# Softmax chain of the paged attention drawn apart by one to three slots, and TensorE's steps in it set behind VectorE's

## The chip, the cores and the metric

The kernel runs on one core of a Trainium2 chip. The metric is the device time of one launch in microseconds (us). TensorE (PE) does the matrix products, VectorE (DVE) the reductions and elementwise work, ScalarE (ACT) activations and copies, GpSimd (POOL) issues the gathers, and SyncE (SP) issues the other loads. Each engine runs its own instruction stream in order; semaphores tie the streams together.

## The reference, cut to what matters

One decoder layer for a prompt of 512 tokens and for 8 samples of one token. A sample attends over 2048 cached positions (16 pages of 128) and its own token. The part that the change touches:

```python
def one_seq(args):                       # one of 8 samples
    qi, ckv_i, kpe_i, pages = args
    ckv_all = jnp.concatenate([cache_ckv[pages].reshape(past, D_LATENT), ckv_i], axis=0)
    ...
    k = mla_keys(ckv_all, kpe_all, w_uk, g_k)
    sc = jnp.einsum('qhd,khd->hqk', qi, k).astype(jnp.float32) * scale
    sc = jnp.where(mask[None], sc, -jnp.inf)
    p = jax.nn.softmax(sc, axis=-1).astype(ckv_all.dtype)
    o_lat = jnp.einsum('hqk,kc->qhc', p, ckv_all)
    return jnp.einsum('qhc,chv->qhv', o_lat, w_uv)
```

Beside it runs the expert mixer of the prompt: for each of 512 (token tile, expert slot) pairs a row of `peer_u` is gathered for 128 tokens and multiplied with the hidden state, the result goes through a gelu, and a row of `peer_v` is gathered and added with that weight.

## The kernel before

The function `experts` holds this last stage, about the last 1600 us of the launch. Its clock is the **slot** `x`: every engine's stream is written as a loop over x, and in each slot DVE takes one gathered row of `peer_u` (L2745), one of `peer_v` (L2648) and one part of the search for the next experts (`search`). ACT turns four dot products at a time into weights (gelu, L2470); DVE multiplies them by the gate (L2758) two slots later. So DVE may be at most about two slots ahead of ACT.

The 128 pages of the samples are laid over the same slots, one every 2.94 slots (`page_slot`). For page g, PE transposes it (`turn`, L2233 and, for pairs, L2237) one page ahead, ACT copies the transposed page (L2445), PE multiplies it with the keys' weights in three banks in three slots (`page_bank`, L2258, with L2255 for the rotary part), and ACT sums the squares (L2459).

When a sample's 16 pages are through, its softmax runs as a **chain** of short steps, each placed a number of slots behind `end[q]`, which is 5 slots after the sample's last page. The function `ending(x, behind)` names the samples whose step lies in slot x. The steps with their lines, engines and slots before the change:

- L2667 DVE 0, L2500 ACT 1 (root), L2671 to L2675 DVE 3 (scores, and the maximum of each row)
- L2286 PE 4 (turns the maxima), L2678 and L2679 DVE 6 (maximum of each head, on a diagonal), L2289 PE 6 (spreads it), L2682 DVE 8 (subtracts it), L2503 ACT 8 (exp)
- L2685 DVE 10 (sum of each row), L2292 PE 10 (sum over rows), L2688 DVE 12 (reciprocal)
- L2298 and L2299 PE 12 (**the weighing**: 17 products of the probabilities with the 16 pages and the new token; semaphore `weighed`), L2506 ACT 13 (copy), L2303 PE 16 (turn), L2692 DVE 19 (scale)

The pages lie in a ring of 24 (`NPG`). SP loads pages 8 to 127 in order in `load_page` (L2080 to L2082); page g of 24 and above waits until the sample that used its place has been weighed:

```python
if g >= NPG:
    sp.wait_ge(weighed, (g - NPG) // NT + 1)
```

So 16 loads follow each weighing of samples 0 to 6, the first of them page 24 + 16q. PE's `turn(g)` waits on a semaphore shared by four pages of the ring, hence until that page and the next three, 4 x (256 + 32) KB, have all landed. `turn(24 + 16q)` stands in PE's stream at slot end[q] + 18, ahead of a bank of the page before. A PE step of the chain waits in PE's stream for what it needs, and holds up all pages behind it.

Of the kernel before, what the change touches and what calls it, by code (L numbers as in the profile page):

```python
# [28 lines left out]
TS = 8  # L29
# [1839 lines left out]
def experts(nc, A, K, L, parts, shared, D_, outs):  # L1869


    with ExitStack() as ctx:
# [131 lines left out]
        end = [page_slot[(q + 1) * NT - 1] + PAGE_LAG for q in range(TS)]  # L2004
        ending = lambda x, behind: [q for q in range(TS) if end[q] + behind == x]
        TAIL = end[-1] + 20
# [155 lines left out]
        def _(pe):  # L2162
# [118 lines left out]
            for x in range(XEND):  # L2281
                if x == page_slot[0] - 2:
                    turn(0)
                for q in ending(x, 4):
                    pe.wait_ge(topped, q + 1)
                    pe.transpose(psO[0:H, 0:P], top[:, :], K["ident"][:, :]).then_inc(top_turned, 1)  # L2286
                for q in ending(x, 6):
                    pe.wait_ge(diag8_made, q + 1)
                    pe.matmul(psO[:, 128:128 + H], K["ones"][0:H, :], diag8[:, :], start=True, stop=True).then_inc(top_spread, 1)  # L2289
                for q in ending(x, 10):  # L2290
                    pe.wait_ge(sums_made, q + 1)
                    pe.matmul(psO[:, 0:H], K["ones"][:, :], part_sum[:, :], start=True, stop=True).then_inc(sums_spread, 1)  # L2292
                for q in ending(x, 12):
                    pe.wait_ge(exped_p, q + 1)
                    pe.wait_ge(shared, q + 1)
                    for t in range(NT):
                        to = psO[32 * (t % 4):32 * (t % 4) + 32, :]
                        pe.matmul(to, s[:, t, :], page_rows(ring(q * NT + t)), start=(t < 4), stop=(t >= NT - 4 and t % 4 != 0), skip_group_check=True)  # L2298
                    pe.matmul(psO[0:32, :], s[0:TS, NT, :], L["ckv_new"][:, :], start=False, stop=True, skip_group_check=True).then_inc(weighed, 1)  # L2299
                for q in ending(x, 16):  # L2300
                    pe.wait_ge(o_copied, q + 1)
                    for k in range(KL):
                        last = pe.matmul(psO[:, k * H:(k + 1) * H], o_raw[:, k * P:(k + 1) * P], sel[:, :], start=True, stop=True)  # L2303
                    last.then_inc(o_turned, 1)
# [88 lines left out]
        def _(act):  # L2393
# [72 lines left out]
            for x in range(XEND):  # L2466
# [23 lines left out]
                if x in page_at:  # L2490
# [3 lines left out]
                    if g % NT == 1 and 2 <= g // NT + 1 < TS:  # L2494
                        b = g // NT + 1
                        act.wait_ge(keyed, 3 * NT * (b - 1))
                        act.activation(wx[:, :, 0:QW] if b % 2 == 0 else wx[:, :, WX - QW:WX], L["q_lat"][:, :, b, :], ACT.Copy).then_inc(q_set, 1)
                for q in ending(x, 1):
                    act.wait_ge(meaned, q + 1)
                    act.activation(rstd[:, :, :], rstd[:, :, :], ACT.Sqrt, scale=1.0 / DQK, bias=K["eps"][:, :]).then_inc(rooted, 1)  # L2500
                for q in ending(x, 8):
                    act.wait_ge(lowered, q + 1)
                    act.activation(s[:, :, 0:H], s[:, :, 0:H], ACT.Exp, scale=SCALE).then_inc(exped_p, 1)  # L2503
                for q in ending(x, 13):
                    act.wait_ge(weighed, q + 1)
                    act.activation(o_raw[:, :], psO, ACT.Copy).then_inc(o_copied, 1)  # L2506
# [67 lines left out]
        def _(dve):  # L2574
# [82 lines left out]
            for x in range(XEND):  # L2657
                for i, p in parts_at(x):
                    search(i, p)
                for t in range(1, TT):  # L2660
                    if t >= 2 and x == RESIDUAL_AT[t]:
                        residual(t)
                    if x == NORM_AT[t]:
                        norm(t)
                for q in ending(x, 0):
                    dve.wait_ge(drained, 3 * NT * (q + 1))
                    dve.tensor_tensor(rstd[:, :, :], ss[:, q % 2], kss[:, q % 2].unsqueeze(2).to_broadcast([P, NT, H]), ALU.add).then_inc(meaned, 1)  # L2667
                    then(dve.tensor_tensor(latent(q), latent(q), turned_part(q), ALU.add))
                for q in ending(x, 3):
                    dve.wait_ge(rooted, q + 1)  # L2670
# [4 lines left out]
                    dve.tensor_reduce(top[:, :], s[:, :, 0:H].rearrange("p t h -> p h t"), X, ALU.max).then_inc(topped, 1)  # L2675
                for q in ending(x, 6):
                    dve.wait_ge(top_turned, q + 1)
                    then(dve.tensor_reduce(top_row[:, :], psO[0:H, 0:P], X, ALU.max))  # L2678
                    dve.tensor_scalar(diag8[:, :], K["ident"][0:H, 0:H], top_row[:, :], None, ALU.mult).then_inc(diag8_made, 1)  # L2679
                for q in ending(x, 8):  # L2680
                    dve.wait_ge(top_spread, q + 1)
                    dve.tensor_tensor(s[:, :, 0:H], s[:, :, 0:H], psO[:, 128:128 + H].unsqueeze(1).to_broadcast([P, NT + 1, H]), ALU.subtract).then_inc(lowered, 1)  # L2682
                for q in ending(x, 10):
                    dve.wait_ge(exped_p, q + 1)
                    dve.tensor_reduce(part_sum[:, :], s[:, :, 0:H].rearrange("p t h -> p h t"), X, ALU.add).then_inc(sums_made, 1)  # L2685
                for q in ending(x, 12):
                    dve.wait_ge(sums_spread, q + 1)
                    dve.reciprocal(share[:, :], psO[:, 0:H]).then_inc(shared, 1)  # L2688
                for q in ending(x, 19):
                    dve.wait_ge(o_turned, q + 1)  # L2690
# [212 lines left out]
```

## Time and profile before

| | us |
|---|---|
| median of 3 runs | 2788.58 |
| lowest, highest | 2781.38, 2794.58 |
| the profiled execution | 2792.53 |
| its span | 2790.8 |

The profiled execution took 1.7 us more than its span and lies 3.95 us above the median. The chains of samples 0 to 7 begin at 1395, 1561, 1722, 1882, 2035, 2194, 2352 and 2508 us of the span. In the rows a wait stands in square brackets: how long the engine was idle ahead of the instruction, and who ended it. "issue" means that the profile shows nothing that the engine waited for, and "remote" a semaphore whose sender the profile doesn't name. Ends of matrix products are modelled.

### The profile page before, as it was taken

To read this page: it belongs to the slowest core of one execution; us is meant where nothing else is said; L and a number is where in the kernel's file an instruction comes from. 1 tells how busy PE (TensorE), PEld (TensorE's weight loads), DVE (VectorE), ACT (ScalarE), POOL (GpSimd) and SP (SyncE) were. 2 spreads that over 40 slices of the span, in tenths; PEclk is the share of its full clock that TensorE was granted. 3 is DMA by queue.
4 is the path that set the end of the run, shared out by engine and by line. 5 is a ranking of instruction groups with operands and counts; after the bars stand their busy time and mean duration, and the time that the engine had idled before them with its cause. 6 is when DMAs were issued, how large, how long until landed. Compare 5 with 4: busy or idle time off the path is not lost.

```text
span 2790.8 us, 36382 instructions
## 1 busy us (share of the span) xinstructions
PE 2265.5 (81%) x11497; PEld 1599.6 (57%) x11497; DVE 2148.8 (77%) x4141; ACT 895.5 (32%) x3506; POOL 1332.6 (48%) x1209
## 2 busy tenths in 40 slices
PE   5999999979989895868878898898889888973242
PEld 3999998864468652445545555465556555542020
DVE  3765788975652269878878888789898889889777
ACT  3431103332430021124443444344444534440110
POOL 1222231130011127666666566676676666667565
PEclk8999999999999997989988999899999999985566
DMA  6325876570066579999889798989999899999997
GB/s 196 100 75 157 227 224 159 130 224 18 1 180 201 189 282 385 393 395 338 307 323 382 269 382 324 363 324 347 387 334 369 296 390 360 356 362 366 400 339 276
DMA packets 385725, 776.48 MB, mean 278 GB/s; under 512 B 50473, under 2 KB 200058, under 8 KB 385497
## 3 DMA queue, kind: packets, MB, share of 16 engines
q0 software_dynamic: 154704, 562.94, 54.2%
q1 hardware_dynamic: 209498, 186.53, 21.8%
q10 hardware_dynamic: 21332, 24.70, 2.8%
q8 instruction: 92, 1.51, 0.2%
q14 instruction: 99, 0.81, 0.1%
HBM read 744.85 MB, written 29.37 MB: 277 GB/s over the span
## 4 chain that ended last, share of the span: by engine, by line
PE 30%; another core or an unknown queue 14%; issue 7%; DVE 6%; DMA 4%; SPq 3%; ACT 2%; POOL 0%; POOLq 0%; DVEq 0%; ACTq 0%
PE mix_pair L2258 20%; PE mix_pair L2201 3%; DVE mix_pair L2648 3%; PE mix_pair L2169 2%; DVE mix_u L2745 2%; DMA all_shared<-in_peer_keys 2%; ACT mix_pair L2459 1%; PE mix_pair L2233 1%; DMA mix_u<-in_peer_u,mix_ids 1%; SPq L2082 1%; SPq L2081 1%; SPq L2080 1%; PE mix_pair L2208 1%; PE mix_pair L2328 0%
## 5 line engine op out<-in xcount | busy, mean ns | idle before, releaser
L2258 PE MATMUL mix_pair<-pag_wx,pag_ckvT 128*128 128x384 f32 (+3 forms) x3072 | 997.6, 480 | 108.6 <-issue 61.7
L2258 PEld LDWEIGHTS mix_pair<-pag_wx,pag_ckvT 128*128 128x128 f32 x3072 | 601.4, 201 | 436.4 <-issue 149.4
L2159 POOL DMA_INDIRECT mix_v<-in_peer_v,mix_ids x512 | 635.7, 1242 | 338.7 <-issue 173.8
L2648 DVE SCALAR_TENSOR_TENSOR mix_pair<-mix_v,mix_coef,mix_pair 128x1024 f32<-128x1024 f32 x508 | 652.0, 1284 | 1.2 <-DMA mix_v<-in_peer_v,mix_ids 0.9
L2152 POOL DMA_INDIRECT mix_u<-in_peer_u,mix_ids x512 | 507.8, 992 | 302.8 <-issue 152.4
L2745 DVE CUSTOM_DVE_ANT_0 mix_u<-mix_u,mix_h 128x1024 f32<-128x1024 f32 x512 | 620.8, 1212 | 17.5 <-DMA mix_u<-in_peer_u,mix_ids 13.0
L2459 ACT ACTIVATE mix_pair<-mix_pair 128x128 f32<-128x128 f32 x1024 | 270.6, 264 | 524.8 <-PE mix_pair L2258 237.8
L373 PE MATMUL inp_ps<-inp_h_hi,inp_w_hi 128*128 128x260 f32 x1168 | 340.4, 291 | 17.7 <-DVE inp_w_lo L367 9.8
L375 PE MATMUL inp_ps<-inp_h_hi,inp_w_lo 128*128 128x260 f32 x1168 | 333.9, 286 | 0.0
L374 PE MATMUL inp_ps<-inp_h_lo,inp_w_hi 128*128 128x260 f32 x1168 | 333.3, 285 | 0.0
L407 POOL CAST inp_w_hi<-inp_w 128x1024 fp32r<-128x1024 f32 x73 | 92.6, 1268 | 377.0 <-DMA inp_w<-in_w_in 317.5
L373 PEld LDWEIGHTS inp_ps<-inp_h_hi,inp_w_hi 128*128 128x128 f32 x1168 | 224.5, 192 | 22.4 <-issue 20.7
L374 PEld LDWEIGHTS inp_ps<-inp_h_lo,inp_w_hi 128*128 128x128 f32 x1168 | 224.2, 192 | 1.0 <-issue 1.0
L375 PEld LDWEIGHTS inp_ps<-inp_h_hi,inp_w_lo 128*128 128x128 f32 x1168 | 224.1, 192 | 0.0
L2459 ACT ACTIVATION_READ_ACCUMULATOR mix_pair<-mix_pair 128x1 f32 x1024 | 192.6, 188 | 0.0
L407 POOL CAST mrg_w_hi<-mrg_w 128x1024 fp32r<-128x1024 f32 x24 | 29.1, 1211 | 293.8 <-DMA mrg_w<-in_w_br_a 257.0
L2758 DVE TENSOR_TENSOR mix_coef<-mix_coef,mix_gate 128x4 f32<-128x4 f32 x128 | 20.4, 159 | 176.2 <-ACT mix_coef L2470 166.1
L2445 ACT ACTIVATE pag_ckvT<-mix_pair 128x512 f32<-128x512 f32 x128 | 75.6, 590 | 163.4 <-remote 125.7
L367 DVE TENSOR_TENSOR inp_w_lo<-inp_w,inp_w_hi 128x1024 fp32r<-128x1024 f32 x73 | 90.7, 1245 | 40.6 <-POOL inp_w_hi L407 40.2
L2201 PE MATMUL mix_pair<-chs_h2T,chs_wq 128*128 128x512 f32 (+2 forms) x352 | 114.0, 482 | 0.9 <-ACT chs_h2T L2428 0.6
L2470 ACT ACTIVATE mix_coef<-mix_dots 128x4 f32<-128x4 f32 x128 | 26.0, 203 | 216.4 <-DVE mix_dots L2745 203.7
L2201 PEld LDWEIGHTS mix_pair<-chs_h2T,chs_wq 128*128 128x128 f32 x352 | 59.8, 193 | 50.4 <-issue 38.4
(541 smaller groups left out, 3221.4 us busy)
## 6 DMA issues: line engine op xcount, KB each, us to landing
inp_w<-in_w_in SPq DMA_DIRECT2D x72, 512.0 KB, 4.3
pag_ckv<-in_cache_ckv SPq DMA_DIRECT2D x80, 256.0 KB
mrg_w_ada<-in_w_ada SPq DMA_DIRECT2D x16, 1024.0 KB, 8.5
all_shared<-in_cache_ckv SPq DMA_DIRECT2D x48, 256.0 KB
chs_wq<-in_peer_wq SPq DMA_DIRECT2D x11, 1024.0 KB
keep_proj<-stp_out ACTq DMA_DIRECT2D x32, 260.0 KB, 4.0
stp_st<-in_state_ssm POOLq DMA_DIRECT2D x8, 1024.0 KB
out_ssm_s<-stp_st POOLq DMA_DIRECT2D x8, 1024.0 KB
```

The source lines that it names most:

```text
L367: dve.tensor_tensor(lo, x, hi.bitcast(F32), ALU.subtract).then_inc(lo_made, 1)
L373: pe.matmul(out, w_hi, x_hi, start=first, stop=False)
L374: pe.matmul(out, w_hi, x_lo, start=False, stop=False)
L375: return pe.matmul(out, w_lo, x_hi, start=False, stop=last)
L407: pool.tensor_copy(self.hi[:, c % 4], self.w[:, c % 2]).then_inc(self.rounded, 1)
L2152: pool.indirect_dma_start(u[:, x % UR, :], None, u_rows, bass.IndirectOffsetOnAxis(at, 0)).then_inc(u_in[x % UR], 16)
L2159: pool.indirect_dma_start(v[:, y % VR, :], None, v_rows, bass.IndirectOffsetOnAxis(at, 0)).then_inc(v_in[y % VR], 16)
L2201: last = pe.matmul(bank[2 + side][:, 0:w], wq[:, n % 2, k, side * P:(side + 1) * P], h2T[:, k, cols], start=(k == 0), stop=(k == KD - 1))
L2258: last = pe.matmul(to, ckvT[:, g % 2, k, :], wx[:, k, lo:hi], start=(k == 0), stop=(k == KL - 1))
L2459: last = act.activation(psN[j][:, at:at + NOPE], psN[j][:, at:at + NOPE], ACT.Square, accum_out=ss[:, b % 2, t, h:h + 1])
L2648: dve.scalar_tensor_tensor(acc, v[:, r, :], c, acc, ALU.mult, ALU.add).then_inc(v_used[r], 1)
L2745: dve.tensor_tensor_reduce(u[:, r, :], u[:, r, :], h2[:, t % 2, :], 1.0, 0.0, ALU.mult, ALU.add, dots[:, t % 2, slot:slot + 1]).then_inc(u ...
```

## The change

Only the slots of the chain's steps change. `ending` gets a third argument, the distance for the last sample (q = 7), which keeps the old one; samples 0 to 6 use the new. No instruction's shape or operands change. The short diff, without the lines whose numbers stay (DVE 0 and 3, ACT 1):

```diff
-        ending = lambda x, behind: [q for q in range(TS) if end[q] + behind == x]
+        ending = lambda x, behind, last: [q for q in range(TS) if end[q] + (behind if q < TS - 1 else last) == x]
...
-                for q in ending(x, 4):
+                for q in ending(x, 5, 4):
                     pe.wait_ge(topped, q + 1)
...
-                for q in ending(x, 6):
+                for q in ending(x, 8, 6):
                     pe.wait_ge(diag8_made, q + 1)
...
-                for q in ending(x, 10):
+                for q in ending(x, 13, 10):
                     pe.wait_ge(sums_made, q + 1)
...
-                for q in ending(x, 12):
+                for q in ending(x, 15, 12):
                     pe.wait_ge(exped_p, q + 1)
                     pe.wait_ge(shared, q + 1)
...
-                for q in ending(x, 16):
+                for q in ending(x, 18, 16):
                     pe.wait_ge(o_copied, q + 1)
...
-                for q in ending(x, 8):
+                for q in ending(x, 10, 8):
                     act.wait_ge(lowered, q + 1)
...
-                for q in ending(x, 13):
+                for q in ending(x, 16, 13):
                     act.wait_ge(weighed, q + 1)
...
-                for q in ending(x, 6):
+                for q in ending(x, 7, 6):
                     dve.wait_ge(top_turned, q + 1)
...
-                for q in ending(x, 8):
+                for q in ending(x, 10, 8):
                     dve.wait_ge(top_spread, q + 1)
...
-                for q in ending(x, 10):
+                for q in ending(x, 12, 10):
                     dve.wait_ge(exped_p, q + 1)
...
-                for q in ending(x, 12):
+                for q in ending(x, 15, 12):
                     dve.wait_ge(sums_spread, q + 1)
...
-                for q in ending(x, 19):
+                for q in ending(x, 21, 19):
                     dve.wait_ge(o_turned, q + 1)
```

Counted in slots, PE's step stood in the same slot as the DVE step that feeds it in three places (6/6, 10/10, 12/12) and one slot behind in one (3/4). Now it stands two behind (3/5), one behind (7/8 and 12/13) and in the same slot (15/15).

PE's stream in the first sample, from the end of the weighing (L2299) to the turn of page 24 (the last L2233 row). `pag_wx,pag_ckvT` are the page banks, `mix_o_raw` the turn of the sample's result. Before:

```order
L2299 MATMUL mix_pair<-all_ckv_new,mix_s 32x512
L2233 MATMUL mix_pair<-all_ident,pag_ckv 128x128 x4
L2237 MATMUL mix_pair<-all_ident,pag_kpe 128x128
L2258 MATMUL mix_pair<-pag_wx,pag_ckvT 128x384 x8
L2258 MATMUL mix_pair<-pag_wx,pag_ckvT 128x264 x4
L2233 MATMUL mix_pair<-all_ident,pag_ckv 128x128 x4
L2258 MATMUL mix_pair<-pag_wx,pag_ckvT 128x384 x4
L2303 MATMUL mix_pair<-mix_sel,mix_o_raw 128x8 x4
L2258 MATMUL mix_pair<-pag_wx,pag_ckvT 128x384 x4
L2255 MATMUL mix_pair<-mix_q_pair,pag_kpeT 128x16
L2258 MATMUL mix_pair<-pag_wx,pag_ckvT 128x264 x4
L2233 MATMUL mix_pair<-all_ident,all_shared 128x128 x4
```

Two pages' banks lay between the weighing and the turn of page 24. The same stretch of PE's stream with the change:

```order
L2299 MATMUL mix_pair<-all_ckv_new,mix_s 32x512
L2233 MATMUL mix_pair<-all_ident,pag_ckv 128x128 x4
L2258 MATMUL mix_pair<-pag_wx,pag_ckvT 128x384 x8
L2255 MATMUL mix_pair<-mix_q_pair,pag_kpeT 128x16
L2258 MATMUL mix_pair<-pag_wx,pag_ckvT 128x264 x4
L2303 MATMUL mix_pair<-mix_sel,mix_o_raw 128x8 x4
L2233 MATMUL mix_pair<-all_ident,all_shared 128x128 x4
```

One page's banks lie between them now; the other page has moved ahead of the weighing.

DVE's stream in the first sample, the stretch that ends with the reciprocal of the sums (L2688, `mix_share`), which the weighing waits for. Before:

```order
L2758 TENSOR_TENSOR mix_coef<-mix_coef,mix_gate 128x4
L2648 SCALAR_TENSOR_TENSOR mix_pair<-mix_v,mix_coef,mix_pair 128x1024
L1830 MAX mix_v<-mix_s 128x8
L1831 MAX mix_v<-mix_s 128x8
L2745 ISA mix_u,mix_dots<-mix_u,mix_h 128x1024
L2745 ISA mix_dots 128x1
L2648 SCALAR_TENSOR_TENSOR mix_pair<-mix_v,mix_coef,mix_pair 128x1024
L1833 MAX_INDEX mix_at<-mix_v,mix_s 128x8
L1834 MAX_INDEX mix_at<-mix_v,mix_s 128x8
L2688 RECIPROCAL mix_share<-mix_pair 128x8
```

With the change, the stretch that ends with it:

```order
L1840 MAX mix_best<-mix_cand 128x8
L2745 ISA mix_u,mix_dots<-mix_u,mix_h 128x1024
L2745 ISA mix_dots 128x1
L2758 TENSOR_TENSOR mix_coef<-mix_coef,mix_gate 128x4
L2648 SCALAR_TENSOR_TENSOR mix_pair<-mix_v,mix_coef,mix_pair 128x1024
L1842 MAX_INDEX mix_j<-mix_best,mix_cand 128x8
L1843 MATCH_REPLACE mix_cand<-mix_best,mix_cand 128x256
L2688 RECIPROCAL mix_share<-mix_pair 128x8
```

DVE's reciprocal comes three slots later in its stream; it stood behind part 3 of the search (L1833, L1834) and stands behind part 6 (L1842, L1843).

## Rows read from the trace of the kernel before

**Rows 1.** The page: engine, busy us (share of the span) xinstructions.

```profile
PE 2265.5 (81%) x11497; PEld 1599.6 (57%) x11497; DVE 2148.8 (77%) x4141; ACT 895.5 (32%) x3506; POOL 1332.6 (48%) x1209
```

**Rows 2.** Busy time by stretch: us, then PE, PEld, DVE, ACT, POOL; clock, DMA.

```profile
1400.00:2500.00 1100.00, 952.00 (x3582) 610.96 (x3580) 947.94 (x1880) 481.41 (x2475) 730.85 (x656) 0.93 0.94 348
```

**Rows 3.** Groups by line, 1400 to 2500 us: busy us, mean ns | idle before.

```profile
L2648 DVE SCALAR_TENSOR_TENSOR mix_pair<-mix_v,mix_coef,mix_pair 128x1024 f32<-128x1024 f32 x324 | 415.8, 1283 | 0.3 <-issue 0.3
...
L2470 ACT ACT_TABLE_LOAD x31 | 39.8, 1283 | 0.5
```

**Rows 4.** DVE's waits, 1400 to 2500 us: us in total, times, longest.

```profile
DVE mix_coef L2758 <- ACT mix_coef L2470: 101.5, 19, 9.5
```

**Rows 5.** PE's waits, 1400 to 2500 us.

```profile
PE mix_pair L2258 <- issue: 45.2, 20, 9.8
PE mix_pair L2258 <- ACT mix_pair L2459: 31.6, 13, 5.5
PE mix_pair L2289 <- DVE mix_diag L2679: 14.9, 6, 4.2
...
PE mix_pair L2233 <- DMA pag_kpe<-in_cache_kpe: 5.6, 2, 4.2
...
PE mix_pair L2298 <- issue: 2.9, 4, 1.2
PE mix_pair L2292 <- issue: 1.5, 2, 1.1
```

**Rows 6.** Timeline, sample 1: start us, us, engine, line, operation [idle before].

```profile
1589.73 0.59 PE L2289 MATMUL mix_pair<-mix_diag,all_ones 8*128 8x8 f32 x2 [2.43 <-DVE mix_diag L2679]
...
1608.33 0.20 DVE L2688 RECIPROCAL mix_share<-mix_pair 128x8 f32<-128x8 f32 x1
1608.71 1.92 PE L2298 MATMUL mix_pair<-pag_ckv,mix_s 128*32 128x512 f32 x16
```

**Rows 7.** Timeline, sample 0, from the weighing to the turn of page 24.

```profile
1439.81 1.92 PE L2298 MATMUL mix_pair<-all_shared,mix_s 128*32 128x512 f32 x16
...
1453.69 0.00 SPq L2081 DMA_DIRECT2D all_shared<-in_cache_ckv  x1
...
1455.19 0.60 ACT L2445 ACTIVATE pag_ckvT<-mix_pair 128x512 f32<-128x512 f32 x1 [12.46 <-remote]
...
1463.28 0.33 SPq L2082 DMA_DIRECT2D pag_kpe<-in_cache_kpe  x1
...
1464.53 0.16 DVE L2758 TENSOR_TENSOR mix_coef<-mix_coef,mix_gate 128x4 f32<-128x4 f32 x1 [7.10 <-ACT mix_coef L2470]
...
1472.48 0.60 PE L2233 MATMUL mix_pair<-all_ident,all_shared 128*128 128x128 f32 x4
```

**Rows 8.** Timeline, samples 3 and 5: weighing, fourth page's issue, turn of its group.

```profile
1922.25 1.92 PE L2298 MATMUL mix_pair<-all_shared,mix_s 128*32 128x512 f32 x16 [0.60 <-issue]
...
1935.80 0.33 SPq L2082 DMA_DIRECT2D pag_kpe<-in_cache_kpe  x1
...
1948.00 0.66 PE L2233 MATMUL mix_pair<-all_ident,all_shared 128*128 128x128 f32 x4 [1.37 <-DMA pag_kpe<-in_cache_kpe]
...
2232.62 3.64 PE L2298 MATMUL mix_pair<-pag_ckv,mix_s 128*32 128x512 f32 x32 [0.89 <-issue]
...
2257.33 0.69 SPq L2082 DMA_DIRECT2D pag_kpe<-in_cache_kpe  x1
...
2268.49 0.88 PE L2233 MATMUL mix_pair<-all_ident,pag_ckv 128*128 128x128 f32 x4 [4.23 <-DMA pag_kpe<-in_cache_kpe]
```

**Rows 9.** Timeline, sample 6: waits of ACT and DVE behind the weighing.

```profile
2404.74 0.60 ACT L2445 ACTIVATE pag_ckvT<-mix_pair 128x512 f32<-128x512 f32 x1 [13.32 <-remote]
...
2408.52 0.16 DVE L2758 TENSOR_TENSOR mix_coef<-mix_coef,mix_gate 128x4 f32<-128x4 f32 x1 [6.24 <-ACT mix_coef L2470]
```

**Rows 10.** DMA queues, 1440 to 1475 us: packets, MB, share of 16 engines.

```profile
q0 software_dynamic: 2600, 9.46, 74.0%
q1 hardware_dynamic: 2215, 2.34, 19.7%
```

More of the change, by code:

```diff
@@ L2497, in _ @@
                         act.activation(wx[:, :, 0:QW] if b % 2 == 0 else wx[:, :, WX - QW:WX], L["q_lat"][:, :, b, :], ACT.Copy).then_inc(q_set, 1)
-                for q in ending(x, 1):
+                for q in ending(x, 1, 1):
                     act.wait_ge(meaned, q + 1)
                     act.activation(rstd[:, :, :], rstd[:, :, :], ACT.Sqrt, scale=1.0 / DQK, bias=K["eps"][:, :]).then_inc(rooted, 1)
-                for q in ending(x, 8):
+                for q in ending(x, 10, 8):
                     act.wait_ge(lowered, q + 1)
                     act.activation(s[:, :, 0:H], s[:, :, 0:H], ACT.Exp, scale=SCALE).then_inc(exped_p, 1)
-                for q in ending(x, 13):
+                for q in ending(x, 16, 13):
                     act.wait_ge(weighed, q + 1)
@@ L2664, in _ @@
                         norm(t)
-                for q in ending(x, 0):
+                for q in ending(x, 0, 0):
                     dve.wait_ge(drained, 3 * NT * (q + 1))
@@ L2668, in _ @@
                     then(dve.tensor_tensor(latent(q), latent(q), turned_part(q), ALU.add))
-                for q in ending(x, 3):
+                for q in ending(x, 3, 3):
                     dve.wait_ge(rooted, q + 1)
```

## The prediction

> **What bounds the kernel now.** I read the page first [rows 1]: PE and DVE both busy about four fifths of the span, neither saturated. The change acts only while samples 0 to 6 are in work, so I read the stretch from 1400 to 2500 us on its own [rows 2]: of 1100 us PE is busy 952 and DVE 948. The two are equally loaded and each is idle about 150 us, so what counts is how they are tied. There are 324 slots in the stretch (one L2648 each) [rows 3]: DVE works 948 / 324 = 2.93 us in a slot, PE 952 / 324 x 2.94 = 8.6 us for a page, and a slot lasts 1100 / 324 = 3.40 us.
>
> Then the waits. DVE waits 101.5 us of its 152 for ACT's gelu [rows 4], which is the sign that DVE has come two slots ahead of ACT, and ACT in turn is held by the pages. PE waits 14.9 us for DVE's diagonal in samples 0 to 6, and 2.9 and 1.5 us at the weighing and the sums [rows 5], 19.3 us together: in the chain PE is the one that is ahead. Behind the chain it is the other way round. Sample 0 shows the pattern [rows 7]: the weighing starts at 1439.81, ACT gets its next page only at 1455.19 after 12.46 us idle, and DVE then waits 7.10 us for the gelu at 1464.53. All seven samples have these waits of ACT at the first page copy behind the weighing: 12.46, 4.48, 11.76, 6.75, 11.07, 11.17 and 13.32 us, the first and last in [rows 7, 9], together 71.0. DVE waits 46.0 us in about the 30 us behind them (7.10 in sample 0 and 6.24 in sample 6 are shown). So **the end of a chain is bound by PE and the pages, its middle by DVE**.
>
> One more row decides the case. `turn` of the first page that must be reloaded waits for DMA in two samples, 5.6 us together [rows 5], at 1948.00 and 2268.49 [rows 8]. The reload begins only when the weighing is done, so this slack is already used up twice.
>
> **The change part by part.**
>
> *PE's steps behind DVE's (5, 8, 13).* No instruction is added. PE reaches its step a slot or two after DVE has done its own, 2.9 us or more of lead against a mean diagonal wait of 14.9 / 6 = 2.5 us, so the waits at L2289 and L2292 go, about 16 us. What is late next is the weighing: it stays in the same slot as DVE's reciprocal (15/15, was 12/12), and PE must wait there until DVE gets to it. In sample 1 PE starts it 0.18 us after the reciprocal ends [rows 6], though it had lost 2.43 us at the diagonal. What PE no longer waits at slot 8 it will wait at slot 15, since DVE sets the pace in the chain's middle and does not get faster. The gain is between 0 and the 19.3 us of all three waits; I take 2 us, near the low end, because the row shows PE on time at the weighing in spite of the wait.
>
> *DVE's and ACT's steps later.* DVE does the same work in other slots: 0. ACT's exp moves among the gelus, and four more table loads stand in its stream (109 for 105), 4 x 1.28 us [rows 3] on an engine busy 481 of 1100 us [rows 2]: 0, at most 5 us where ACT is late. DVE's last step keeps its distance of three slots from PE's turn of the result (18/21, was 16/19): 0. The chain ends at 21 slots, far from the next at 47: no buffer is in use twice.
>
> *The weighing three slots later.* This is the main term. SP's stream is unchanged, but its 16 loads per sample start from `weighed`, and PE's `turn(24 + 16q)` keeps its slot, end + 18. The distance from weighing to turn falls from six slots to three, one page of banks instead of two. The time for three slots is 3 x 2.93 = 8.8 us by the engines' work, 10.2 us by the clock. The time from weighing to landing stays: SP issues the fourth page at 1463.28 in sample 0, 23.5 us after the weighing's start, and PE turns at 1472.48 [rows 7]; samples 3 and 5 took 1948.00 - 1922.25 = 25.8 and 2268.49 - 2232.62 = 35.9 us to the landing itself [rows 8]. With the change PE gets to the turn about 8.8 us sooner after the weighing than before.
>
> So PE waits for the pages in every sample, 8.8 us less the slack it had. Samples 3 and 5 had none. For the other five no row has the landing. It lies between the last issue and the turn; the gap is 9.2 us in sample 0 [rows 7], while the two measured landings took 1948.00 - 1935.80 = 12.2 and 11.2 us after theirs [rows 8]. The slack is therefore between 0 and 9; I take 2.5, near 0, as the gap is already shorter than either measured landing. The added wait of PE is 2 x 8.8 + 5 x 6.3 = 49 us, between 18 (all slack large) and 71 (none, 10.2 us each).
>
> How much of it reaches the end? Nothing absorbs it on ACT, which needs the turned page before it can go on to the gelu. DVE is two slots ahead at most. The nearest rows are the waits behind the weighings before: 71.0 us of ACT became 46.0 us of DVE, 0.65. I take 0.65 x 49 = 32 us, bounds 0.65 x 18 = 12 and 0.65 x 71 = 46.
>
> *Sum.* +32 - 2 = +30 us. The profiled execution would go from 2792.5 to about 2822.5; against the median of the runs, 3.95 us below it, 2788.6 + 30 = **2818.6 us**, with 2798 to 2835 as this case's own range.
>
> **The Trainium skill.** DMA: Bandwidth & Descriptors, section Two cost components, gives a transfer about 2.0 us fixed plus its bytes over 436 GB/s; an estimate from that page for the four pages, 1.18 MB, is 4.7 us. The same page (Issuing engines are not separate DMA queues) says that transfers from all engines share the 16 DMA engines and interleave. The trace sides with the second here: the gathers' queue takes 74.0% of the engines and the queue of the page loads 19.7% [rows 10], and the measured landings took 11.2 and 12.2 us after the last issue. If the first rule held alone the reload would be in time, and the sum would be near 0.
>
> **Rivals.**
>
> *Pages in time* (no change). The pages of samples 0, 1, 2, 4 and 6 land well ahead of their turns, and gathers, which stop when DVE stops, free the DMA engines for them. Then only samples 3 and 5 pay, 17.6 us on PE, of which DVE, not at its two-slot limit, feels perhaps a third: +6 - 2, 2793 us, within 2775 and 2802. For: ACT's idle times say that DVE and the gathers stop just there. Against: the gap of 9.2 us from last issue to turn, and a turn that comes 8.8 us sooner.
>
> *The waits at the diagonal were real* (faster). PE's time lost at L2289 and L2292 delays the pages behind them, and through ACT's gelu DVE. With them gone PE enters the weighing ahead, and ACT's 71 us behind the weighings shrink. It decides if PE is late at the weighing, not waiting for `shared`, and if the reload is hidden too. All 19.3 us come back: 2769 us, 2763 to 2774. For: the waits are there in all seven samples. Against: PE starts the weighing within 0.2 us of the reciprocal in sample 1 [rows 6] and waits for it elsewhere [rows 5], so it was not late.
>
> *It doesn't do what it says.* PE's waits move to the weighing and nothing goes: part of the forecast, whose gain term is 2 us.
>
> **How the numbers follow.** Chances: the forecast 0.58, pages in time 0.23, diagonal waits real 0.19. About 0.5%, 14 us, is what a measurement of this kernel can tell from no change, so the bounds are 2774.6 and 2802.5. The forecast's low end reaches a little under 2802.5, so slower 0.56, same 0.26, faster 0.18. The range that leaves out two in ten runs from 2771 (half of the faster case) to 2836.
>
> **What the profile would show.** Right: L2289 and L2292 no longer wait for DVE in samples 0 to 6, the weighing waits for `mix_share` instead; L2233 waits for the DMA of `pag_kpe` in most of the seven samples, some 4 to 9 us each and 49 us in total (5.6 before); DVE's wait for the gelu grows from 101.5 to about 130 us; the seven starts of the chain lie about 155 to 165 us apart as now, or 4 us more. Wrong: if L2233's waits for DMA stay under 15 us, the reload term is mis-sized; if they grow and DVE's do not, the factor 0.65 is; if the weighing does not wait for the reciprocal and the time falls, the second rival holds. Samples 7 and the stretch behind 2500 us must look the same, only shifted.

## The result, and the profile after

The changed kernel took 2820.4 us (median of 10 runs, 2807.47 to 2833.79) against 2790.8 us of the kernel before beside it (10 runs, 2781.38 to 2809.06): a ratio of 1.0101, 95% interval 1.0073 to 1.0128, so 20 to 36 us slower and 28 us in the middle. The forecast was 2818.6 us. In a later set of runs the same pair gave 1.0054 (1.0026 to 1.0081), 7 to 23 us and 15 in the middle; by the medians alone it is 20.5 us (2814.73 against 2794.18). The two intervals overlap in a thin strip only; I take "slower by 15 to 28 us" for the size. The profiled execution took 2810.65 us, its span is 2809.0 us: 18.1 us more than the profiled execution before.

The profile's page has the same number of instructions on PE and DVE. In the chain of work that ended last, PE's share fell from 30% to 18% and that of "another core or an unknown queue" rose from 14% to 25%: more of the way to the end leads over releases for which the trace names no engine; which ones they are it doesn't show. Page of the changed kernel, busy times and the chain's shares:

```profile
PE 2255.0 (80%) x11497; PEld 1592.0 (57%) x11497; DVE 2152.1 (77%) x4141; ACT 899.3 (32%) x3510; POOL 1333.1 (47%) x1209
...
another core or an unknown queue 25%; PE 18%; issue 6%; SPq 5%; DVE 5%; DMA 4%; ACT 1%; POOL 1%; POOLq 0%; DVEq 0%; ACTq 0%
```

The stretch of samples 0 to 6 (columns as in [rows 2]) has every engine doing less in the same 1100 us: PE 925.8 against 952.0, DVE 922.2 against 947.9.

```profile
1400.00:2500.00 1100.00, 925.80 (x3516) 594.26 (x3515) 922.21 (x1838) 473.82 (x2426) 714.39 (x637) 0.92 0.93 339
```

PE's waits in it (line waited for: us in total, times, longest), which answer to [rows 5]; the stretch is taken to 2520 us, since sample 6 ends later now:

```profile
PE mix_pair L2233 <- DMA pag_kpe<-in_cache_kpe: 60.8, 7, 15.5
PE mix_pair L2258 <- issue: 26.9, 22, 4.0
PE mix_pair L2303 <- ACT mix_o_raw L2506: 17.3, 6, 5.8
PE mix_pair L2298 <- issue: 15.3, 4, 4.2
PE mix_pair L2258 <- ACT mix_raw L2463: 14.7, 6, 6.1
PE mix_pair L2298 <- DVE mix_share L2688: 11.0, 3, 4.4
...
PE mix_pair L2258 <- ACT mix_pair L2459: 5.8, 4, 4.1
PE mix_pair L2292 <- DVE mix_part_sum L2685: 4.3, 4, 2.7
...
PE mix_pair L2289 <- DVE mix_diag L2679: 0.6, 1, 0.6
```

Read it from the top. PE's wait for the page's DMA stood at 5.6 us in two samples; it is 60.8 us in all seven. The handshakes, as I call PE's waits for DVE at L2289 and L2292, have not both gone: L2289 fell from 14.9 us to 0.6, but L2292 rose: its largest row from 1.5 to 4.3 us, its two rows together from 2.4 to 5.2. The weighing waits in all seven samples, 11.0 + 15.3 = 26.3 us, against 2.9 before. New, and in no sentence of the forecast, is L2303: PE's turn of the result waits 17.3 us for ACT's copy. And the waits at the page banks, which were the largest before, shrank: L2258 stood at 45.2 + 31.6 us in its two largest rows and has 26.9 + 14.7 + 5.8 in three now; with L2255 and all smaller rows it is 101.0 against 65.8 us. DVE's wait for the gelu, which answers to [rows 4]:

```profile
DVE mix_coef L2758 <- ACT mix_coef L2470: 136.9, 25, 14.8
```

Sample 5 is the worst one. Timeline (start us, us, engine, line, operation, idle before):

```profile
2256.05 0.18 DVE L2688 RECIPROCAL mix_share<-mix_pair 128x8 f32<-128x8 f32 x1
...
2256.38 4.05 PE L2298 MATMUL mix_pair<-pag_ckv,mix_s 128*32 128x512 f32 x20 [3.98 <-issue]
...
2268.93 0.60 ACT L2445 ACTIVATE pag_ckvT<-mix_pair 128x512 f32<-128x512 f32 x1 [14.97 <-remote]
...
2275.61 0.59 ACT L2506 ACTIVATE mix_o_raw<-mix_pair 128x512 f32<-128x512 f32 x1
...
2276.26 1.87 PE L2303 MATMUL mix_pair<-mix_sel,mix_o_raw 128*128 128x8 f32 x8 [5.82 <-ACT mix_o_raw L2506]
...
2276.91 0.33 SPq L2082 DMA_DIRECT2D pag_kpe<-in_cache_kpe  x1
...
2293.64 1.12 PE L2233 MATMUL mix_pair<-all_ident,pag_ckv 128*128 128x128 f32 x4 [15.51 <-DMA pag_kpe<-in_cache_kpe]
...
2294.80 0.60 ACT L2445 ACTIVATE pag_ckvT<-mix_pair 128x512 f32<-128x512 f32 x1 [17.09 <-PE mix_pair L2233]
```

The share is ready at 2256.05 and PE, which had waited for it, weighs at once. ACT gets its next page only at 2268.93, after 14.97 us idle, and the result behind it; PE waits 5.82 us for that copy, turns the result, and stands before the page until 2293.64. Weighing to landing took 2293.64 - 2256.38 = 37.3 us, and before the change 35.9 [rows 8]. Sample 3 took 24.8 (25.8 before):

```profile
1936.25 3.26 PE L2298 MATMUL mix_pair<-all_shared,mix_s 128*32 128x512 f32 x16 [4.44 <-DVE mix_share L2688]
...
1950.84 0.70 SPq L2082 DMA_DIRECT2D pag_kpe<-in_cache_kpe  x1
...
1961.04 1.12 PE L2233 MATMUL mix_pair<-all_ident,all_shared 128*128 128x128 f32 x4 [10.30 <-DMA pag_kpe<-in_cache_kpe]
```

So in these two samples the reload is as long as it was and only PE comes sooner. In sample 3 PE stood ready 14.5 us after the weighing's start (1961.04 - 10.30 - 1936.25), before the change 24.4 (1948.00 - 1.37 - 1922.25). Two more samples can be compared with a second trace of the kernel before (experiment 9 below), in which PE waited for the page in samples 0 and 2 as well: 22.4 and 27.3 us from the weighing to the landing there, 22.0 and 27.3 in the changed kernel (22.2 and 24.0 in its second trace).

The weighing itself became longer too, which no term of the forecast has. The same 32 products in sample 5 take 3.64 us before [rows 8] and 5.3 us now. Busy time by stretch, the weighing of sample 5 before and with the change; the last three columns are TensorE's granted clock (1.00 is 2.4 GHz, 0.50 is 1.2), the share of the DMA engines and GB/s:

```profile
2232.62:2236.20 3.58, 3.58 (x33) 1.10 (x33) 3.58 (x7) 0.00 (x0) 2.67 (x4) 1.00 0.91 317
```

```profile
2256.38:2261.70 5.32, 5.32 (x33) 1.59 (x34) 5.32 (x13) 0.00 (x0) 4.41 (x4) 0.68 1.03 406
```

PE had just waited 3.98 us for the share, against 0.89 before, and part of the weighing ran at the lower clock. All weighings together (L2298) are 45.3 us of PE against 31.9. It is not a loss in total: with fewer long waits ahead of them the banks (L2258) take 971.6 us against 997.6, and PE's busy time of the launch went down from 2265.5 to 2255.0 us. So in sum the clock cost PE no time. That each of the seven weighings ends some 1.7 us later, and its reload with it, can't be a large cost either: experiment 4 has 42.8 us of weighing and is no slower than the kernel before.

### The profile page after: what moved, and what is told of

Read it like the earlier page. It is cut to its first block, busy times and chain, and to the rows that moved or that the text cites. A ratio compares the mean times of both kernels' runs of the same rounds, so it can differ in the third digit from the quotient of the medians.

```text
span 2809.0 us, 36386 instructions
## 1 busy us (share of the span) xinstructions
PE 2255.0 (80%) x11497; PEld 1592.0 (57%) x11497; DVE 2152.1 (77%) x4141; ACT 899.3 (32%) x3510; POOL 1333.1 (47%) x1209
## 4 chain that ended last, share of the span: by engine, by line
another core or an unknown queue 25%; PE 18%; issue 6%; SPq 5%; DVE 5%; DMA 4%; ACT 1%; POOL 1%; POOLq 0%; DVEq 0%; ACTq 0%
PE mix_pair L2258 9%; PE mix_pair L2201 3%; DVE mix_pair L2648 2%; PE mix_pair L2169 2%; SPq L2082 2%; SPq L2081 2%; DMA all_shared<-in_peer_keys 1%; DVE mix_u L2745 1%; SPq L2080 1%; DMA mix_u<-in_peer_u,mix_ids 1%; PE mix_pair L2328 1%; PE mix_pair L2233 1%; DMA chs_wq<-in_peer_wq 1%; DMA pag_kpe<-in_cache_kpe 1%
## 5 line engine op out<-in xcount | busy, mean ns | idle before, releaser
L2258 PE MATMUL mix_pair<-pag_wx,pag_ckvT 128*128 128x384 f32 (+3 forms) x3072 | 971.6, 471 | 57.8 <-issue 29.1
L2159 POOL DMA_INDIRECT mix_v<-in_peer_v,mix_ids x512 | 648.9, 1267 | 358.5 <-DVE mix_pair L2648 187.1
L2258 PEld LDWEIGHTS mix_pair<-pag_wx,pag_ckvT 128*128 128x128 f32 x3072 | 590.3, 197 | 373.2 <-issue 95.2
L2152 POOL DMA_INDIRECT mix_u<-in_peer_u,mix_ids x512 | 496.5, 970 | 292.2 <-issue 150.7
L2459 ACT ACTIVATE mix_pair<-mix_pair 128x128 f32<-128x128 f32 x1024 | 270.5, 264 | 460.2 <-PE mix_pair L2258 208.9
L2459 ACT ACTIVATION_READ_ACCUMULATOR mix_pair<-mix_pair 128x1 f32 x1024 | 192.6, 188 | 0.0
```

Of the source, the lines that this page charges most:

```text
L2152: pool.indirect_dma_start(u[:, x % UR, :], None, u_rows, bass.IndirectOffsetOnAxis(at, 0)).then_inc(u_in[x % UR], 16)
L2159: pool.indirect_dma_start(v[:, y % VR, :], None, v_rows, bass.IndirectOffsetOnAxis(at, 0)).then_inc(v_in[y % VR], 16)
L2258: last = pe.matmul(to, ckvT[:, g % 2, k, :], wx[:, k, lo:hi], start=(k == 0), stop=(k == KL - 1))
L2459: last = act.activation(psN[j][:, at:at + NOPE], psN[j][:, at:at + NOPE], ACT.Square, accum_out=ss[:, b % 2, t, h:h + 1])
```

## The experiments

All ratios are to the kernel before on the same chip in the same set of runs, with 95% intervals; 0.1% is 2.8 us. Experiments 1 to 4 ran on one chip, 5 to 12 on another in two sets. The kernel before took 2767.4 us in the first set, 2771.1 and 2794.2 in the other two, so only ratios can be compared from set to set; the changed kernel ran beside 9, 11 and 12 alone. Each view of waits is from one execution, and its sums vary: the page wait of the kernel before is 5.6 us in one trace and 16.3 in another. In the diffs, a call `ending(x, n, m)` puts a step in slot n behind the sample's end for samples 0 to 6 and in slot m for the last, as in the change. PE's waits are from its view of waits, with samples 0 to 6 in the stretch.

**1. The handshakes alone.** Kernel before, PE's two products one slot behind DVE.

```diff
-                for q in ending(x, 6):          # PE, diag8_made
+                for q in ending(x, 7, 6):
-                for q in ending(x, 10):         # PE, sums_made
+                for q in ending(x, 11, 10):
```

> The kernel before, with only PE's two products drawn one slot behind VectorE's steps for samples 0 to 6: the maximum's spread (L2289) in slot 7, the sums' (L2292) in slot 11. The weighing and all behind it stay where they were. My theory (the handshake waits are exchanged for others): L2289 and L2292 wait for nothing, DVE's L2682 and L2688 may wait instead, and the time is within 5 us of the kernel before (0 to -5). The rival (the two waits, 19.3 us of PE, are real time): 10 to 19 us faster.

Measured: 0.9986 (0.9957 to 1.0015), 4 us faster with 0 well inside. The interval ends at 12 us faster, so that of the rival's 10 to 19 us only the edge is left. Of the waits at L2289 and L2292 about 2 us are left in samples 0 to 6, and what PE saved it waits for the share at the weighing instead, 15.4 + 7.0 us:

```profile
PE mix_pair L2233 <- DMA pag_kpe<-in_cache_kpe: 15.9, 4, 7.7
PE mix_pair L2298 <- DVE mix_share L2688: 15.4, 5, 4.2
...
PE mix_pair L2298 <- issue: 7.0, 2, 3.8
```

**2 and 3. The weighing alone, three and five slots later.** Kernel before; the chain ahead of the weighing is untouched.

```diff
-                for q in ending(x, 12):         # PE weighs
+                for q in ending(x, 15, 12):     # 3: (x, 17, 12)
-                for q in ending(x, 13):         # ACT copies the result
+                for q in ending(x, 16, 13):     # 3: (x, 18, 13)
-                for q in ending(x, 16):         # PE turns it
+                for q in ending(x, 19, 16):     # 3: (x, 21, 16)
-                for q in ending(x, 19):         # DVE's last step
+                for q in ending(x, 22, 19):     # 3: (x, 24, 19)
```

> The kernel before, with only the weighing and what follows it three slots later for samples 0 to 6 (weighing slot 15, ScalarE's copy 16, turn of the result 19, DVE's product 22); maximum, exponential, sums and share stay in their slots. My theory (page loads that start at the weighing are late for the turns): PE's wait for pages at L2233 rises from 5.6 us (2 waits) to 45 to 60 us (7 waits), and the time by 25 to 35 us. The rival (loads are in time, the chain's own new waits cost the time): L2233 stays below 15 us and the time within 8 us of the kernel before.

> As the run with the weighing three slots later, but five later (weighing slot 17, copy 18, turn 21, product 24), one slot ahead of the turn of the first page that its loads bring. My theory: two slots of some 3 us less for each of seven samples, all of it into the wait since no slack is left at three: L2233 waits 85 to 105 us and the time is 30 to 42 us above that of three slots later (55 to 75 above the kernel before). The rival: the wait for pages is covered by other engines' lateness, and the step from three to five costs under 15 us.

Measured: 1.0128 (1.0086 to 1.0169), +35 us, and 1.0276 (1.0228 to 1.0324), +76 us. The later weighing without the rest makes the kernel slower by at least what the whole change did, with the handshakes still there (16.0 us). PE's page waits, of three slots and of five:

```profile
PE mix_pair L2233 <- DMA pag_kpe<-in_cache_kpe: 85.7, 7, 21.9
...
PE mix_pair L2289 <- DVE mix_diag L2679: 16.0, 6, 4.1
```

```profile
PE mix_pair L2233 <- DMA pag_kpe<-in_cache_kpe: 127.8, 7, 24.5
```

Both waits are larger than expected (60 and 105 were the upper ends), and the 76 us lie just above the 75. The step from three to five slots adds 42.1 us of wait. By the ratios it adds 41 us of time, by the medians 36, and the two traced executions, in which the waits were read, are only 21.6 us apart (2836.42 - 2814.85). So half of the added wait at least is time there, and perhaps all of it. From none to three slots it is less than half, 85.7 us of wait for 35 us of time. I come back to that below.

The two edits move more than the weighing. PE's turn of the result (slots 19 and 21) now stands behind the turn of the reloaded page (slot 18) in PE's stream, where the kernel before (16) and the changed kernel (18) have it ahead. So PE's page wait also holds up the result and DVE's last step with it: in experiment 2 DVE waits 58.4 us for L2303 at L2692, and 84.0 for the gelu. A part of the 35 us can be due to this; it wasn't separated.

**4. The changed kernel, pages waited for by two.** A semaphore for every two pages; loads, their order and all steps as in the changed kernel.

```diff
-        page_in = [S(f"page_in{r}") for r in range(NPG // 4)]
+        page_in = [S(f"page_in{r}") for r in range(NPG // 2)]
...
-                pe.wait_ge(page_in[r // 4], 128 * (g // NPG + 1))
+                pe.wait_ge(page_in[r // 2], 64 * (g // NPG + 1))
```

> The changed kernel, with one semaphore for every two pages in place of every four, so that the turn of a page waits for two pages' loads and not for four. The page loads, their order and all steps are as in the changed kernel. SyncE issues a page each 2.4 us or so (L2081 1453.69 to L2082 1463.28 for four), so the first turn's page wait falls by about 4.8 us for each of seven samples: L2233 from 60.8 us to about 27 us, the time by 20 to 30 us, to within 8 us of the kernel before. The rival (the added time is the chain's own, ScalarE's copy in front of L2303 and the weighing's wait for the share, 43 us of PE together): the time stays within 8 us of the changed kernel.

Measured: 0.9974 (0.9947 to 1.0001), 7 us faster than the kernel before, and by the ratios 0.8 to 1.3% faster than the changed kernel. No changed kernel ran beside it, but the interval lies wholly below both intervals of the changed kernel. One edit that touches nothing but the wait for the pages takes the cost of the change away: the chain's drawn-apart steps and the weighing's wait for the share (10.5 + 10.4 us) are still there, and they cost nothing that can be measured. PE's waits for the page are less than half, not gone, and the wait at L2303 fell with them, from 17.3 to 8.1 us.

```profile
PE mix_pair L2233 <- DMA pag_kpe<-in_cache_kpe: 23.9, 5, 13.2
...
PE mix_pair L2298 <- DVE mix_share L2688: 10.5, 4, 4.4
```

**5 and 6. The same edit in the kernel before, and with the handshakes.** 5 is the kernel before with 4's diff; 6 has 1's diff too.

> The kernel before with one semaphore for every two pages instead of four, nothing else. Its page waits at L2233 were 5.6 us in all, so that there is little to save: 0 to 6 us faster than the kernel before. The rival (waiting for four pages costs more than the page waits show, as a general brake): 10 us or more faster.

> The kernel before with both edits: PE's spread of the maximum and of the sums one slot behind VectorE (slots 7 and 11), and pages waited for by two. The one edit gave 0.9986, the other is expected to give 0 to 6 us; together 2 to 10 us faster than the kernel before. The rival (drawing apart helps only with room behind it, as in the changed kernel with pairs, 0.9974): no better than 4 us.

Measured: 0.9989 (0.9961 to 1.0017) and 0.9991 (0.9958 to 1.0024). No wait for the page's DMA is left in either, and neither differs from the kernel before. So the edit of 4 is no measurable gain by itself; it helped only in the kernel with the late weighing. In 5 the handshakes at L2289 are as before (16.8 us, 7 times).

**7. The changed kernel, result's turn one slot later,** to see what the new wait at L2303 is worth.

```diff
-                for q in ending(x, 18, 16):     # PE turns the result
+                for q in ending(x, 19, 16):
-                for q in ending(x, 21, 19):     # DVE's last step
+                for q in ending(x, 22, 19):
```

> The changed kernel with PE's turn of the result (L2303) in slot 19 instead of 18 and VectorE's product in 22 instead of 21, so that it stands three slots behind ScalarE's copy, as before the change. In the changed kernel L2303 waited 17.3 us for the copy, six times, right ahead of or around the wait for the page. My theory: PE loses that wait but the page wait (60.8 us) takes it over, since the page comes when it comes: L2303 near 0, L2233 65 to 78 us, time within 6 us of the changed kernel (1.008 to 1.012 of the kernel before). The rival (the copy's wait is real time on PE): 10 to 17 us faster than the changed kernel (1.004 to 1.006 of the kernel before).

Measured: 1.0085 (1.0053 to 1.0117), between the changed kernel's own two results. L2303 no longer waits for the copy, and the page wait is 92.9 us, more than expected:

```profile
PE mix_pair L2233 <- DMA pag_kpe<-in_cache_kpe: 92.9, 7, 20.1
```

In the changed kernel the copy's wait stands ahead of the page's and is taken out of it: 60.8 + 17.3 = 78.1 us in the first trace, 62.5 + 13.5 = 76.0 in the second. But the edit does one thing more than it should, the same as in 2 and 3: in slot 19 the turn of the result stands behind the turn of the reloaded page, and DVE's last step then waits for it in every sample:

```profile
DVE all_o_lat L2692 <- PE mix_pair L2303: 75.9, 7, 21.5
```

A gain from the copy and a loss from this can cancel, so what the wait at L2303 is worth stays open. As no changed kernel ran beside this one, a few us either way can't be told from nothing.

**8. The changed kernel, `w_uv` loaded later,** ahead of page 110 and no longer ahead of page 104, the first that sample 5's weighing sets free.

```diff
-                if g == PAGES - 24:
+                if g == PAGES - 18:
```

> The changed kernel with the load of w_uv ahead of page 110 instead of page 104 in SyncE's list, so that sample 5's freed slots are filled with pages first. In the changed kernel sample 5's page wait was 15.5 us against 5.6 to 11.5 for the others. My theory: that wait falls to 6 to 11 us, the time by 2 to 8 us against the changed kernel (1.007 to 1.009 of the kernel before). The rival (w_uv's load shares the DMA engines' bytes wherever it stands, and is only late elsewhere): no change.

Measured: 1.0046 (1.0017 to 1.0076). Against 1.0101 that would be a gain of 15 us, against 1.0054 one of 2: for the time this is inconclusive. Sample 5's wait did what was expected. It was 15.51 us, and 18.14 in the changed kernel's second trace; here it is 9.24. With pages by two the same edit takes it from 13.18 us (experiment 4) to 0.98 (11, below). The seven samples' waits together did not fall: they are 65.1 us (46.1 in five, and 9.83 and 9.14 in two where the trace names no releaser), with 13.68 in sample 0.

**9 to 12. Before, after and two candidates on one chip.** 9 and 10 are the two kernels again. 11 is the changed kernel with 4's and 8's diffs. 12 is the kernel before with 1's, 4's and 8's diffs and the weighing in slot 13 (copy 14, turn of the result 18, last step 21), so that no step of PE shares a slot with the DVE step that it needs, and the page keeps five slots.

> The kernel before, on the chip of the runs beside it, so that its trace can be laid beside theirs: by every theory 1.000, with the handshake waits at L2289 and L2292 near 19 us and page waits at L2233 of 0 to 10 us.

> The changed kernel, on the same chip: by every theory 1.007 to 1.013 of the kernel before. By my theory its page waits at L2233 between 1400 and 2500 us are 55 to 95 us here too (60.8 us in its first trace, 92.9 us in the run with the result's turn in slot 19, on another chip).

> The changed kernel with pages waited for by two and w_uv's load ahead of page 110. The one alone gave 0.9974 of the kernel before, the other 1.0046 where the changed kernel has 1.0101. My theory (both work on the page wait, of which pairs leave 24 us, 13.2 us of it in one turn, sample 5's by its size): page waits fall to 8 to 15 us and the time to 0.993 to 0.997. The rival (after pairs the path runs over VectorE, and page waits no longer count): 0.997 to 0.999, though the page waits fall.

> The kernel before with PE's spread and sums one slot behind (7 and 11), the weighing one slot later (13, copy 14, turn of the result 18, product 21), pages waited for by two, and w_uv ahead of page 110. Here no step of PE stands in the slot of the VectorE step that it needs, and the page keeps five slots. PE's added waits in the chain should be near 0 (L2289, L2292, L2298 under 6 us in all, L2233 under 6 us). If these waits are time on the path: 0.990 to 0.995. If VectorE has taken over as the bound: 0.997 to 1.000, as the other versions without page waits.

Measured: 1.0007 (0.9984 to 1.0029) for the kernel before against itself, 1.0054 (1.0026 to 1.0081) for the changed kernel, a little below the 1.007 that was expected at least, 0.9985 (0.9956 to 1.0014) for 11, 0.9978 (0.9948 to 1.0008) for 12. The page waits fell as expected in both (sample 5's from 18.14 to 0.98 us in 11), but the two times came out at the rival's end. PE's waits, 1400 to 2500 us, of 9, 10, 11 and 12 in turn:

```profile
PE mix_pair L2258 <- issue: 39.1, 19, 6.8
PE mix_pair L2258 <- ACT mix_pair L2459: 38.7, 14, 8.1
PE mix_pair L2255 <- issue: 16.5, 4, 9.4
PE mix_pair L2233 <- DMA pag_kpe<-in_cache_kpe: 16.3, 4, 6.5
PE mix_pair L2289 <- DVE mix_diag L2679: 12.3, 6, 4.2
```

```profile
PE mix_pair L2233 <- DMA pag_kpe<-in_cache_kpe: 62.5, 7, 18.1
PE mix_pair L2258 <- issue: 38.3, 17, 6.8
PE mix_pair L2298 <- issue: 20.4, 6, 4.0
PE mix_pair L2303 <- ACT mix_o_raw L2506: 13.5, 3, 5.5
PE mix_pair L2258 <- ACT mix_pair L2459: 11.9, 5, 4.0
```

```profile
PE mix_pair L2258 <- issue: 40.8, 14, 6.9
PE mix_pair L2303 <- ACT mix_o_raw L2506: 25.0, 4, 9.1
PE mix_pair L2233 <- DMA pag_kpe<-in_cache_kpe: 14.5, 5, 6.2
PE mix_pair L2298 <- issue: 14.4, 4, 4.0
PE mix_pair L2258 <- ACT mix_pair L2459: 13.7, 6, 4.7
```

```profile
PE mix_pair L2258 <- issue: 70.2, 23, 8.5
PE mix_pair L2258 <- ACT mix_pair L2459: 35.3, 14, 7.6
PE mix_pair L2255 <- ACT mix_raw L2463: 16.6, 8, 4.7
...
PE mix_pair L2233 <- DMA pag_kpe<-in_cache_kpe: 3.0, 1, 3.0
...
PE mix_pair L2292 <- DVE mix_part_sum L2685: 1.7, 2, 1.1
PE mix_pair L2289 <- DVE mix_diag L2679: 1.5, 2, 1.0
```

In sums over all rows of these views (us; the chain is L2289, L2292, L2298 and L2303, the banks L2255 and L2258):

| kernel | page's DMA | chain | banks | span |
|---|---|---|---|---|
| 9, before | 16.3 | 19.3 | 101.6 | 2793.0 |
| 10, changed | 62.5 | 46.2 | 66.9 | 2813.5 |
| 11 | 14.5 | 57.8 | 79.4 | 2797.7 |
| 12 | 3.0 | 7.9 | 134.4 | 2790.9 |

Kernel 12 takes away 24.7 us of page and chain waits and its span is 2.1 us shorter; 32.8 us appear at the banks. Kernel 11 has 38.5 us more in the chain than the kernel before and is not measurably slower, beside a changed kernel that is. So PE has some 100 us of waits at the banks, where it needs the page that ACT has copied and a bank that ACT's L2459 and L2463 have emptied (46.0 of the 101.6 us are put down to these two, the rest to "issue"), and waits that come ahead of these largely take their place. That the added page waits of the changed kernel go beyond what the banks can cover is my reading of these sums; it was not tested by itself.

## Why the prediction was right, point by point

**Sign and size.** +30 us were forecast, +28 and +15 measured. The second pair is half of the forecast by the ratio and two thirds by the medians. That the forecast came within 2 us of the first median is therefore partly luck. The first and last start of the chain (traces of 9 and 10) are 1113.0 us apart before and 1133.7 changed, 20.7 us more (L2667: duration ns min/median/max, first and last start us):

```profile
L2667 DVE TENSOR_TENSOR mix_rstd<-mix_ss,mix_kss x8: 264/288/357, 1397.6 to 2510.6; 128x128 f32<-128x128 f32 x8
```

```profile
L2667 DVE TENSOR_TENSOR mix_rstd<-mix_ss,mix_kss x8: 266/274/293, 1396.0 to 2529.7; 128x128 f32<-128x128 f32 x8
```

**The handshakes' gain, 2 us.** Right. Done alone the edit gives 4 us, with an interval of 12 faster to 4 slower, and the waits moved to the weighing, 22.4 us there. The rival that all 19.3 us of them were real time (0.19) is refuted by experiment 1, whose interval ends at 12 us, and in 12, where hardly any wait stands in their place, the interval ends at 14.5 us. The forecast's argument was PE on time at the weighing in spite of its wait; one of the rows that it leans on reads "issue" and not `mix_share` [rows 5], so that it shows no wait for the share. The views of 9 to 12 suggest a broader reason: what PE waits in the chain largely comes out of its waits at the banks.

**DVE's and ACT's steps, 0.** Right as far as experiments 4 and 11 show: they keep them all and cost nothing. Its working missed one wait. The turn of the result came one slot nearer to ACT's copy (16 to 18, was 13 to 16), and PE waits 17.3 us there. It was priced nowhere; experiment 11 has 25.0 us of it and is no slower than the kernel before, while experiment 7 can't price it.

**The page waits, 49 us.** Nearly right in size: 60.8 - 5.6 = 55.2 added, 20.2 of it in samples 3 and 5 (17.6 forecast) and 35.0 in the other five (31.5). The two steps under it hold where they can be measured. The reload keeps its length (37.3 and 24.8 us in samples 5 and 3 against 35.9 and 25.8), and PE stands ready 9.9 us sooner after the weighing in both, where I had 8.8 by the work and 10.2 by the clock. Experiments 2, 3 and 4 carry the cause: late weighing brings cost and wait, later still brings more of both, and waiting for fewer of the same pages takes the cost away and more than half of the wait. The rival that the pages come in time (0.23) is refuted in all seven samples.

The argument for the slack of 2.5 us was weaker than its result. It set a gap of 9.2 us against the 12.2 and 11.2 us that two landings took after the fourth page's issue. With the change that time is 10.2 us in sample 3 (1961.04 - 1950.84) and 16.7 in sample 5, but only 5.4 in sample 0 (1470.21 - 1464.80) and 2.7 in sample 2 (1802.26 - 1799.56), where the issues themselves came late. The estimate from the Trainium skill, DMA: Bandwidth & Descriptors, section Anatomy of one DMA, Two cost components, was 4.7 us for the four pages; the page fits it to loads that GpSimd issues, while SyncE issues these, and this trace doesn't agree with it as the price of this reload: from the first page's issue to the landing it took 11.1 us in sample 0 (1470.21 - 1459.13) and 25.5 in sample 5 (2293.64 - 2268.16). With that page's other section (Issuing engines are not separate DMA queues) the trace agrees: both queues are on the engines in the same stretch [rows 10], and the engines were busy throughout the weighing of sample 5 (1.03 in its row above).

**The pass-through, 0.65.** The step that is weakest. In the quantity that it was taken from it held in the changed kernel: 55.2 us more on PE became 136.9 - 101.5 = 35.4 us more of DVE waiting for the gelu, 0.64. It is no constant even there: in experiment 2 that wait is 84.0 us, less than before, and DVE waits at L2692 instead. As a factor on the time it was too high for this change: 28 us for 55.2 in the first set and 15 for 62.5 - 16.3 = 46.2 in the second (0.3 to 0.5). From the kernel before to three slots later (experiment 2) it was 35 us for 69 to 80 us of added wait (85.7 less 16.3 or 5.6), about a half; from three to five slots between 0.5 and 1. A model that fits these better is a cover, the waits at the banks, and a higher price for what goes beyond it; how much the cover takes is not measured, and the factors set one execution's waits against the ratio of many. The forecast came out near because the page wait was taken a little too small and the factor too large. The range I gave, 12 to 46 us for this term, holds 15, 28 and 35. The low end of the whole range, 2798, takes this term at 12 and the gain at 2 us, though the gain was allowed to reach 19.3.

**Looked for and found:** L2289 quiet, `mix_share` at the weighing, DVE's gelu wait 136.9 (130 forecast). L2292 is not quiet: it waits 5.2 us, 4.3 of it for DVE. The page waits are in all seven samples, but from 3.8 to 15.5 us, a wider spread than the 4 to 9 I had. The first and last start of the chain are 1112.7 us apart in the trace before and 1137.6 in this one, 24.9 us more for seven samples:

```profile
L2667 DVE TENSOR_TENSOR mix_rstd<-mix_ss,mix_kss x8: 269/284/294, 1394.6 to 2532.2; 128x128 f32<-128x128 f32 x8
```

**Still open.** How the cost divides between PE's later pages, the result's turn and the slower weighing was not taken apart. No version beats the kernel before beyond doubt. Experiments 1, 4, 5, 6, 11 and 12 lie at 0.9974 to 0.9991, each with 1 still in its interval. Their mean, 0.9984, suggests a gain of some 0.2%, and I can't say which edit would bring it. What sets the pace when PE has 134 us of bank waits and no others was not tested either; that DVE waits longer for the gelu there than before (115.3 against 91.0 us) says only that it is not DVE's work alone.

## What to carry to other kernels

When a step that frees buffers is moved, find the transfer that its signal starts and count the slots from the signal to the first use of what is loaded: a step may be drawn away from its partner only as far as that distance allows. If the distance is short, look first at how many transfers the first user waits for; halving the group here paid back the whole cost of the change (0.9974, against 1.0101 and 1.0054). Look also at what stands behind that first user on its engine: a step moved behind it inherits its wait, as L2303 did in experiments 2, 3 and 7. And before you remove a wait, look at the wait behind it on the same engine: as long as an engine waits again further down, waits can trade places; add up all of them on that engine before you price one.

## What was not expected of the hardware

The start of the reload isn't tied to PE's records as closely as the code suggests. In sample 3 of the changed kernel the weighing's rows end at 1942.20 and SyncE's first page load is issued at 1943.42, 1.2 us later; in sample 0 it is 5.0 us (1454.11 to 1459.13) and in sample 6 12.4 us (2429.60 to 2442.04). ACT starts its next page, turned on PE just behind the weighing, at about the same moment as SyncE: at 1943.49, 1460.62 and 2442.09. Ends on PE are modelled, so this may be PE itself being later than its rows; no run tells this apart from a slow release.

The reload's length varies by a factor of 1.7 from sample to sample with the same bytes: 22.0 us (sample 0) to 37.3 us (sample 5) from the weighing's start, 28.0 us in the mean of seven. In sample 5 `w_uv` stands ahead of the pages, and explains part: with its load moved (experiment 8) that sample's reload took 25.7 us. The same trace has 28.2 us in sample 0, against 22.0, so the spread has another source too.
